# Expert matrices loaded as two transfers of 4 MB a half pair in place of four of 2 MB, routing by halves of the tokens, and the last loads cut into parts

## The diff under test

A pair's w1 now comes in two steps (`kk` 0 and 1), each of two 4 MB loads with 32 KB in a run for each partition; TensorE waits once for the whole of a step, and a load waits until a whole half of the ring is free. The order of rows inside xT follows (step 4 in place of step 2), and the bias is added ahead of the wait for xT. The output projection, the norm, the routing and the first gather are done for tokens 0 to 127 first and for tokens 128 to 255 after them; the gates and the counts are finished in the middle of block 0. The norm gain is folded into the router's weights, where it stood on the tokens. In the last block the second w1 step lands in three parts and w2 in five, the combination of the block before moves from ahead of k = 4 to ahead of k = 2, and the copy of x_acc into PSUM from behind w1 to ahead of k = 6. Removed lines of the routing stand in the listing above and are left out of this cut.

```diff
         def w1_slot(odd, k, x):
-            return (4 * (k // 2) + 2 * x + k % 2 + W1P * odd) % RING
+            return (8 * (k // 4) + 4 * x + k % 4 + W1P * odd) % RING
...
+        def w1_load_rows(eng, e, kk, j0, j1, x, odd, landed):
+            slot = w1_slot(odd, 4 * kk + j0, x)
+            eng.dma_start(ring[:, slot:slot + j1 - j0, :], w1_rows(e, kk)[:, j0:j1, :]).then_inc(landed, 16)
...
             def load_w2(i, es, odd):
+                sp.wait_ge(w1_used, i * W1P + W1P // 2)
                 for m in range(W2P):
-                    sp.wait_ge(w1_used, i * W1P + 2 * m + 2)
                     for x in range(2):
                         w2_load(sp, es[x], m, x, odd)
             def load_block(i, es, odd, after_odd, last=False):
-                for kk in range(W1P // 2):
-                    if kk < W1P // 4 and after_odd != odd:
-                        sp.wait_ge(w1_used, (i - 1) * W1P + W1P // 2 + 2 * kk + 2)
-                    else:
-                        sp.wait_ge(w2_used, (i - 1) * W2P + kk % W2P + 1)
+                if after_odd != odd:
+                    sp.wait_ge(w1_used, i * W1P)
+                else:
+                    sp.wait_ge(w2_used, i * W2P)
+                for x in range(2):
+                    w1_load_rows(sp, es[x], 0, 0, 4, x, odd, w1_in[0])
+                if last:
+                    for j0, j1, landed in ((0, 2, w1_part_in[0]), (2, 3, w1_part_in[1]), (3, 4, w1_in[1])):
+                        for x in range(2):
+                            if j0 == 0:
+                                sp.wait_ge(w2_used, (i - 1) * W2P + x + 1)
+                            w1_load_rows(sp, es[x], 1, j0, j1, x, odd, landed)
+                else:
                     for x in range(2):
-                        w1_load_pair(sp, es[x], kk, x, odd)
+                        sp.wait_ge(w2_used, (i - 1) * W2P + x + 1)
+                        w1_load_rows(sp, es[x], 1, 0, 4, x, odd, w1_in[1])
                 if last:
-                    sp.wait_ge(w1_used, i * W1P + 2)
-                    for x in range(2):
-                        w2_load(sp, es[x], 0, x, odd)
-                    sp.wait_ge(w1_used, i * W1P + 4)
+                    sp.wait_ge(w1_used, i * W1P + W1P // 2)
                     for half in range(2):
                         for x in range(2):
-                            w2_load_half(sp, es[x], 1, half, w2_piece(i, 1, x, half, odd), w2_in[1] if half else w2_half_in)
+                            w2_load_half(sp, es[x], 0, half, w2_piece(i, 0, x, half, odd), w2_in[0] if half else w2_part_in[0])
+                    for x in range(2):
+                        w2_load_half(sp, es[x], 1, 0, w2_piece(i, 1, x, 0, odd), w2_part_in[1])
+                    for j in (2, 3):
+                        for x in range(2):
+                            w2_load_row(sp, es[x], 1, j, x, odd, w2_in[1] if j == 3 else w2_part_in[2])
                 else:
                     load_w2(i, es, odd)
+            sp.wait_ge(w1_used, 1)
+            w2_load_half(sp, 0, 0, 0, w2_piece(0, 0, 0, 0, 0))
+            w2_load_half(sp, 0, 1, 0, w2_piece(0, 1, 0, 0, 0))
             sp.wait_ge(w1_used, 2)
-            w2_load_half(sp, 0, 0, 1, w2_piece(0, 0, 0, 1, 0))
+            w2_load_half(sp, 0, 1, 1, w2_piece(0, 1, 0, 1, 0))
             for half in range(2):
+                sp.wait_ge(w1_used, 3 + half)
                 w2_load_half(sp, 1, 0, half, w2_piece(0, 0, 1, half, 0))
-            sp.wait_ge(w1_used, 4)
-            for half in range(2):
-                w2_load_half(sp, 0, 1, half, w2_piece(0, 1, 0, half, 0))
...
+            def choose(tt):
+                dve.wait_ge(logit_ps, tt + 1)
+                step(V.scalar_tensor_tensor(logit[:, tt, :], pair[:, tt, 0:E], x_rs[:, tt:tt + 1], misc[:, 0, :], ALU.mult,
                                             ALU.add))
+                step(V.max(top8[:, tt, :], logit[:, tt, :]))
                 least = top8[:, tt, 3:4]
                 mark(V.tensor_scalar(gt[:, tt, :], logit[:, tt, :], least, 0.0, ALU.is_gt, ALU.add,
                                      accum_out=over[:, tt:tt + 1]))
+                step(V.tensor_scalar(eq[:, tt, :], logit[:, tt, :], least, None, ALU.is_equal))
+                mark(V.tensor_scalar(need[:, tt:tt + 1], over[:, tt:tt + 1], -1.0, 4.0, ALU.mult, ALU.add))
+                step(V.tensor_tensor_scan(cum[:, tt, :], ones[:, 0:E], eq[:, tt, :], 0.0, ALU.mult, ALU.add))
+                step(V.scalar_tensor_tensor(pick[:, tt, :], cum[:, tt, :], need[:, tt:tt + 1], eq[:, tt, :], ALU.is_le, ALU.mult))
+                V.tensor_tensor(pick[:, tt, :], pick[:, tt, :], gt[:, tt, :], ALU.add).then_inc(picked, 1)
+                V.tensor_scalar(neg_top[:, tt:tt + 1], top8[:, tt, 0:1], -1.0, None, ALU.mult).then_inc(top_ready, 1)
+            def rank_and_select(tt):
+                dve.wait_ge(picked, tt + 1)
+                dve.wait_ge(rank_ps, tt + 1)
+                step(V.scalar_tensor_tensor(rank_m[:, tt, :], rank_bank[:, E * tt:E * tt + E], 1.0, pick[:, tt, :], ALU.add,
+                                            ALU.mult))
+                step(V.tensor_scalar(rank_m[:, tt, :], rank_m[:, tt, :], 1.0, None, ALU.subtract))
+                for x in range(2):
+                    V.tensor_scalar(sel[:, tt, SLOT * x:SLOT * x + SLOT], iota[:, 0:SLOT], rank_m[:, tt, x:x + 1], None,
+                                    ALU.is_equal).then_inc(sel_ready, 1)
+            add_x1(0, 0)
+            add_x1(0, 1)
+            square_sum(0)
+            inverse_root(0)
+            normed(0)
+            add_x1(1, 0)
+            choose(0)
+            add_x1(1, 1)
+            square_sum(1)
+            rank_and_select(0)
+            inverse_root(1)
+            choose(1)
+            normed(1)
+            rank_and_select(1)
...
+            def w_out_products(kh, n, tt):
+                w_ = piece(P_WOUT + 2 * kh + n)
+                for k in range(4):
+                    ins = T.matmul((pair, bank01)[n][:, tt, :], hT[:, 4 * kh + k, P * tt:P * tt + P], w_[:, k, :],
+                                   start=(kh == 0 and k == 0), stop=(kh == 1 and k == 3))
+                if tt == 1:
+                    ins.then_inc(piece_used, 1)
+                elif kh == 1:
+                    ins.then_inc(x1_ps, 1)
+            pick = route[:, 5, :, :]
+            def ranks(tt):
+                pe.wait_ge(picked, tt + 1)
+                at = rank_bank[:, E * tt:E * tt + E]
+                if tt == 1:
+                    T.matmul(at, ones[:, :], pick[:, 0, :], start=True, stop=False)
+                T.matmul(at, before[:, :], pick[:, tt, :], start=(tt == 0), stop=True).then_inc(rank_ps, 1)
...
+            pe.wait_ge(mT_ready, 2)
+            w_out_products(0, 0, 0)
+            w_out_products(0, 1, 0)
+            turn_merged(1)
+            w_out_products(0, 0, 1)
+            pe.wait_ge(mT_ready, 4)
+            w_out_products(1, 0, 0)
+            w_out_products(1, 1, 0)
+            w_out_products(0, 1, 1)
+            turn_x1(0, 0)
+            turn_x1(0, 1)
+            w_out_products(1, 0, 1)
+            router(0)
+            w_out_products(1, 1, 1)
+            turn_x1(1, 0)
+            ranks(0)
+            turn_x1(1, 1)
+            router(1)
+            first_gather(0)
+            ranks(1)
+            first_gather(1)
+            def finish_routing():
+                T.matmul(count_bank, ones[:, :], pick[:, 0, :], start=True, stop=False)
+                T.matmul(count_bank, ones[:, :], pick[:, 1, :], start=False, stop=True).then_inc(rank_ps, 1)
+                pe.wait_ge(gates_ready, 2)
                 for tt in range(TT):
+                    ins = T.transpose(pair[0:E, 0, P * tt:P * tt + P], route[:, 1, tt, :], ident[:, :])
+                ins.then_inc(gT_ps, 1)
+                pe.wait_ge(picked, 3)
...
+                pe.wait_ge(xT_ready, 2 * i + 1)
                 for k in range(W1P):
                     if k == W1P // 2:
                         pe.wait_ge(xT_ready, 2 * i + 2)
-                    if k % 2 == 0:
-                        pe.wait_ge(w1_in[k // 2], i * 32 + 64)
+                        if not later:
+                            finish_routing()
+                    if k % 4 == 0:
+                        pe.wait_ge(w1_in[k // 4], i * 32 + 128)
...
-                for k in range(W1P - 2):
-                    if k % 2 == 0:
-                        pe.wait_ge(w1_in[k // 2], i * 32 + 64)
-                    if k == W1P // 2:
+                for k in range(W1P - 1):
+                    if k == 2:
                         pe.wait_ge(xT_ready, 2 * i + 2)
                         combine(i - 1, 1)
                         pe.wait_ge(added, 2 * i)
                         combine(i - 1, 0)
+                    if k == W1P - 2:
+                        pe.wait_ge(added, 2 * i + 2)
+                        for tt in range(TT):
```

(149 more changed lines are left out.)

107 lines of the change are left out of this document (19 added, 88 removed).

## What the kernel has to compute

```python
# S = 256 tokens, D = 1024, 32 experts, top 4, all float32
h = rms_norm(x, g1); proj = h @ w_in            # u, q, k, v, two gates
merged = sigmoid(g_ssm) * (ssm(u) @ w_proj_ssm) + sigmoid(g_attn) * (attn(q, k, v) @ w_proj_attn)
x = x + merged @ w_out
h2 = rms_norm(x, norm2_gain)
logits = h2 @ w_router + b_router
top_vals, top_idx = top_k(logits, 4); gates = softmax(top_vals)
for each expert e, on the tokens that chose it:
    hid = h2 @ w1[e] + b1[e]                    # w1[e] is 1024 x 2048, 8 MB
    gate, up = min(hid[::2], 7), clip(hid[1::2], -7, 7)
    y = ((up + 1) * gate * sigmoid(1.702 * gate)) @ w2[e] + b2[e]   # w2[e] is 1024 x 1024, 4 MB
    x[tokens] += gates * y
```

## The kernel as it stood

| | before |
|---|---|
| median of 3 runs | 1271.39 us (1270.51 to 1272.06) |
| profiled execution | 1270.39 us |
| its span in the trace | 1268.6 us |
| TensorE matmul busy | 1161.4 us, 92% |
| VectorE busy | 395.9 us, 31% |
| ScalarE busy | 142.8 us, 11% |
| bytes moved by DMA | 440.99 MB |
| granted TensorE clock, mean | 0.974 of full |

### One profiled run, no edit

One profiled execution on the slowest core, in us unless ns is written; L12 is line 12 of the kernel. 1 busy time (PEld: TensorE's weight loads), 2 busy tenths in 40 slices (PEclk: granted clock), 3 DMA queues, 4 the chain that ended last, 5 costly groups with the idle time before them and its releaser, 6 DMA issues.

```text
span 1268.6 us, 13111 instructions
## 1 busy us (share of the span) xinstructions
PE 1161.4 (92%) x5115; PEld 490.0 (39%) x5115; DVE 395.9 (31%) x929; ACT 142.8 (11%) x328; POOL 59.4 (5%) x65
## 2 busy tenths in 40 slices
PE   7979899999899999898989989898979898898988
PEld 4434444544543434333332424242424324242422
DVE  6997867611424303022120303030302203030302
ACT  2111132510200001000000001010100000000101
POOL 5560000000000000000000000000000000000000
PEclk9989989999799999999999999999999999999999
DMA  9523322695389999999999999999999999999996
GB/s 290 166 67 119 101 74 72 238 363 199 108 337 382 427 427 428 430 428 428 429 428 428 429 428 429 428 429 427 429 429 428 429 429 427 429 429 428 428 427 250
DMA packets 49583, 440.99 MB, mean 348 GB/s; under 512 B 4997, under 2 KB 5202, under 8 KB 23186
## 3 DMA queue, kind: packets, MB, share of 16 engines
q1 hardware_dynamic: 48202, 439.77, 84.1%
q0 software_dynamic: 592, 0.67, 0.4%
q10 hardware_dynamic: 760, 0.15, 0.1%
HBM read 439.54 MB, written 1.05 MB: 347 GB/s over the span
## 4 chain that ended last, share of the span: by engine, by line
PE 59%; DMA 31%; DVE 7%; ACT 1%; issue 1%; SPq 1%; DVEq 0%; ACTq 0%
DMA ring<-in_w_exp 31%; PE pair L1645 16%; PE bank L1607 12%; PE bank L1334 10%; PE t_bank L1554 3%; PE pair L1334 3%; PE y_bank L1554 2%; PE pair L1573 2%; PE bank L1370 1%; PE bank L1383 1%; PE bank L1624 1%; PE pair L1703 1%; PE bank L1667 1%; PE t_bank L1573 1%; PE y_bank L1573 1%; DVE tmp L796 1%
## 5 line engine op out<-in xcount | busy, mean ns | idle before, releaser
L1607 PE MATMUL bank<-ring,zT 128*64 128x512 f32 x1904 | 439.4, 613 | 70.2 <-DMA ring<-in_w_exp 70.0
L1607 PEld LDWEIGHTS bank<-ring,zT 128*64 128x64 f32 x1904 | 142.5, 141 | 366.0 <-issue 307.2
L1181 DVE TENSOR_SCALAR uu<-bank 128x512 f32<-128x512 f32 x30 | 20.8, 692 | 642.4 <-PE bank L1607 642.4
L1645 PE MATMUL pair<-ring,sg 128*64 128x512 f32 x952 | 209.3, 594 | 0.0
L1334 PE MATMUL bank<-ring,hT 128*128 128x512 f32 x288 | 131.4, 610 | 0.0
L1645 PEld LDWEIGHTS pair<-ring,sg 128*64 128x64 f32 x952 | 67.6, 137 | 137.4 <-issue 137.4
L1334 PEld LDWEIGHTS bank<-ring,hT 128*128 128x128 f32 x288 | 55.0, 195 | 69.8 <-issue 69.7
L732 ACT ACTIVATE sg<-uu 128x512 f32<-128x512 f32 x30 | 18.9, 630 | 523.7 <-DVE uu L1181 523.7
L1334 PE MATMUL pair<-ring,hT 128*128 128x512 f32 x128 | 56.7, 596 | 0.0
L746 ACT COPY sg<-pair 128x512 f32<-128x512 f32 x30 | 17.6, 586 | 193.2 <-PE pair L1645 193.2
L1554 PEld LDWEIGHTS t_bank<-sg,qs 128*128 128x128 f32 x256 | 32.9, 204 | 13.8 <-issue 13.8
(11 more groups left out here) (343 smaller groups left out, 860.3 us busy)
## 6 DMA issues: line engine op xcount, KB each, us to landing
ring<-in_w_exp SPq DMA_DIRECT2D x178, 2048.0 KB, 26.9
ring<-in_w_exp SPq DMA_DIRECT2D x25, 1024.0 KB, 8.9
ring<-in_w_in SPq DMA_DIRECT2D x22, 1024.0 KB, 5.2
ring<-in_w_proj_attn SPq DMA_DIRECT2D x4, 1024.0 KB, 9.4
ring<-in_w_out SPq DMA_DIRECT2D x4, 1024.0 KB, 5.5
ring<-in_w_proj_ssm SPq DMA_DIRECT2D x2, 1024.0 KB, 8.2
x_acc<-in_x SPq DMA_DIRECT2D x1, 1024.0 KB, 5.1
ring<-in_w_glu SPq DMA_DIRECT2D x1, 1024.0 KB, 5.0
```

What stands on the lines that cost most here:

```text
L1181: V.tensor_scalar(ga, hid[:, :, :, 0], 7.0, None, ALU.min).then_inc(g_ready, 1)
L1607: ins = T.matmul(hid[n][h, :], xT[:, k, h], w1_piece(i, k, x, odd)[:, N * n:N * n + N], start=False, stop=(k == W1P - 1))
L1645: ins = T.matmul(ps_y[h, c, :], actT[:, f, h], w_, start=(f == 0), stop=(f == KT - 1))
```

## Expected

From about 370 us the expert loads were taken to bound the kernel, at 428 GB/s. With -3 us at the front and +4.4 and +1.5 at the end, about +3, the forecast was 1274.0 us, between 1267 and 1284.

## On the chip

The edit cost 2.0% of the run time.

The kernel with the change takes 1296.76 us (median of 4, 1295.84 to 1299.79); the kernel before took 1271.33 us in the same comparison. The ratio is 1.0204, 95% interval 1.0186 to 1.0223: 2% slower, outside the range that was forecast (1267 to 1284).

A forecast was written before the change was run, and what follows sets the result against it.

The forecast's parts named there:

- routing by halves of the tokens: At the front: output projection's end to first expert product takes 12 us in place of 20.7, so block 0 starts near 337.
- the coarse wait of the second pair's loads: Block 1's loads wait for all of w1: stream starts near 369, not an effective 372; 3 us gained, not 8.
- the coarse steps cost nothing in the middle: Middle blocks: each load is issued some 4 to 5 us before the queue would run dry, so no cost.
- that lead: Middle blocks: TensorE uses 8 MB in 14.2 us, the next 8 MB take 19.6; issue some 4 to 5 us early.
- the clock's dip: Middle blocks: perhaps a dip of the clock at the 5 us idle stretch, as now (8.54 in place of 7.09).
- starting w1 only when half of it has landed: Last block: 57.4 us in place of 53.0 remain after that half's landing, counted as +4.4 us.
- a shorter cover of the activation: At the kernel's end: 1 to 2 us more, entered in the sum as +1.5.
- the sum: Whole kernel: -3 us at the front, +4.4 and +1.5 at the end, about +3.
- TensorE's work in a block: Every block: TensorE needs about 53 of 58.8 us, so it waits for loads.
- 32 KB runs might move bytes faster: w1 loads: 1% faster over 590 us of loading would give 1268 us; a faster kernel was given 0.22.

## Afterwards

### Why the prediction was wrong

The kernel with the whole change took 1296.76 us where the kernel before took 1271.33, a loss of 25.4 us. Its main cause is the coarse waiting that came with the 4 MB loads: SyncE issues w1 only when the whole half of the ring is free, and TensorE starts only when the whole 8 MB have landed. With the loads and waits alone put back to 2 MB each the kernel took 1276.56 us, 1.0066 of before in place of 1.0204, so they cost 17.5 us. Second comes the gather of the tokens, which reads its weights in steps of 4 floats: with only that put back to steps of 2 it took 1283.7 us (1.0105), which makes 12.6 us. The rest of the change gives some back: with both put back it took 1264.3 us where the kernel before took 1268.95.

- **That routing by halves of the tokens brings the first expert product from 345 to about 337 us** was right: 338.1 us, with a gather inside that is slower than was reckoned.
- **That the coarse wait of the second pair's loads gives 5 of those 8 us back** was right on the stream and wrong as a price. The stream began at 368 us where 369 was forecast. But in the kernel with 2 MB steps and the gather in steps of 2, a stream that starts earlier meets a hole of its own near 380 us (157 GB/s from 380 to 385), and with only SyncE's coarse waits added to it the time was 1266.51 us, a ratio of 0.9961 against 0.9949: some 1.5 us, within the intervals. What the front gave in the end shows in the third pair's gather. It starts at 424.6 us before, at 417.1 with 2 MB steps and steps of 2, and at 423.9 with the whole change: 7.5 us won without the coarse steps and the slow gather, and 0.7 with them.
- **That the coarse steps cost nothing in the middle** was the step that failed. It reckoned that TensorE frees a half of the ring 4 to 5 us before the queue runs dry, from 14.2 us of products against 19.6 us of loading. Two terms were left out of that lead. With the gather alone put back to steps of 2, TensorE stood idle for 5.58 us, the granted clock fell to half of full, and the products took 16.69 us where the first half took 13.95; the clock's dip was mentioned, and not subtracted. And after the issue at 779.41 the flow was whole again only from 782, so the lead has to be larger than zero by about that much. What was left was over 1 us of missing flow in that block, and on average half a us a block: 424 in place of 428 GB/s from 500 to 1100 us. With the fast gather, the kernel with coarse steps is 6.9 us behind the one with 2 MB steps at the third pair's gather (424.0 and 417.1 us) and 17.7 behind at the last pair's (1195.5 and 1177.8), so 10.8 us were lost in the thirteen blocks between. With 2 MB transfers and the same coarse waits the time was 1282.2 us, so the size of the transfers is not the cause; and with only one of the two kinds of waits coarse the stream was whole, at 428 GB/s.
- **That starting w1 only when half of it has landed costs 4.4 us in the last block** had the cost too small and the wait in the wrong place. With only TensorE's waits coarse, and a whole stream, the time was 1272.57 us: 8.6 us more by the ratio (1.0017 against 0.9949), 5.8 us between the profiled spans (1270.4 and 1264.6). TensorE waits for no load in the last block there; its last wait, of 4.60 us, is for the second half of w1 in the block before, and it starts the last block 6.2 us later (1207.44 and 1201.29). In the whole change, too, all of the loss stands before the last block's first product.
- **That a shorter cover of the activation costs 1 to 2 us** was too small. At the end, TensorE waited 1.27 and 0.99 us for VectorE and ScalarE, and the 16 products behind that, with the granted clock at 0.50 until 1272 us, took 5.29 us where they took 3.65 before: 3.9 us in all. The kernel with 2 MB steps and steps of 2 has the same waits (1.27 and 0.98 us, then 5.08 us), so this is a cost of the new end and no part of the coarse steps. Its 7.5 us won at the front, less about this much, are the 4.0 us between its span and that of the kernel before (1264.6 and 1268.6).
- **The gather was not in the sum at all.** The diff shows the step going from 2 to 4, the prediction took TensorE's work in a block as unchanged at 53 us, and the gather took 7.8 us in place of 4.1. A weight load of 128 columns took 329 ns with steps of 4 and 196 with steps of 2, on the same data. TensorE then needs 56.7 us and not 53 of each 58.8, which leaves less of the slack that the coarse waits lean on. Even with the stream whole it cost 12.3 us: 6.3 because the stream started later and met a deeper hole in the first two pairs, and 3.6 after the stream's end, about one slow gather, together the 9.9 us between the two profiled spans (1274.5 and 1264.6). The other 2.4 us of the medians no trace places: the profiled execution of the faster kernel was its slowest, 2.6 us above its median. The Trainium skill, "SBUF — State Buffer", section "Door 1: The DMA port swizzle", speaks of lines of 16 bytes in SBUF and of at least two accesses to a line for full speed. By that rule a step of 8 bytes is free and one of 16 is not, and both rows agree; that it is this mechanism, the runs don't show. The same passage of the Trainium skill puts the stride that is free at 4 floats; measured, a step of 4 floats is not free.
- **That 32 KB runs might move bytes faster** was named as the other side. The runs show nothing of it: with every wait the same, 4 MB and 2 MB loads both flow at 424 GB/s.

### What to carry to other kernels

Where loads bound a ring of buffers, count the lead of each issue: when its slots are let go, after the products at the speed that they have behind a wait, against when the queue runs dry, less the time from issue to full flow (about 2.6 us in the one hole that was looked at). Going from 2 to 4 MB a transfer gained nothing here (ratios of 1.0085 and 1.0105 to the kernel before, with the same waits), and when the waits grow with the transfers, the lead and the head start at the end are lost; transfer and wait can be chosen apart. When the order of rows in memory changes, follow it to every operand that is read with it: a step of 4 floats in a matmul's weights made each load 133 ns longer, and with the tokens stored in the other order, still in the larger steps, the kernel was 12.6 us faster.

### What the runs showed of the hardware

Weights read in steps of 4 floats load at 329 ns for 128 columns, in steps of 2 at 196 ns, in the same kernel otherwise. Behind an idle stretch of 5.6 us, 64 products took 16.69 us in place of 13.95, with the granted clock at 0.50 (1.2 of 2.4 GHz) for the first 5 to 6 us of them. Over the whole execution the granted clock was 0.960 to 0.962 in the three profiled kernels with coarse landing and the fast gather, 0.974 in the one with the whole change, where every other of these idle stretches is only 1.5 to 3 us, 0.976 to 0.982 in the three experiments where TensorE waits for two 2 MB loads at a time, and 0.974 in the kernel before. Coarse waits of TensorE alone cost 8.6 us, of SyncE alone 1.5 us, and both together 17 us, because only together did they leave holes in the stream of loads.
